# Compression chunks placed between the query and value chunks of the last mixer

### What does this kernel compute?

```python
def mixer_c(x, w_in, gate_b, cmp_pos, cmp_w1, cmp_w2, w_out, rel_bias):
    p = jnp.einsum('bsd,de->bse', x, w_in)
    q = p[..., :C_OFF_KV].reshape(Bn, S, G, J, E).transpose(0, 2, 3, 1, 4).astype(f32) * (E ** -0.5)
    kv = p[..., C_OFF_KV:C_OFF_GATE].reshape(Bn, S, 3, 2, G, E).astype(f32)
    gates = jax.nn.sigmoid((p[..., C_OFF_GATE:] + gate_b).astype(f32)).reshape(Bn, S, 3, G, J)
    ...
    def compress(t, pos, w1, w2):
        blocks = t[:, cidx] + pos[None, None, :, None, :]
        flat = blocks.transpose(0, 3, 1, 2, 4).reshape(Bn, G, n_cmp, CMP_BLOCK * E)
        return (jax.nn.gelu(flat @ w1) @ w2).astype(f32)

    k_cmp = compress(kv[:, :, 0, 0], cmp_pos[0], cmp_w1[0], cmp_w2[0])
    v_cmp = compress(kv[:, :, 0, 1], cmp_pos[1], cmp_w1[1], cmp_w2[1])
    ...
    # o_c: softmax over the 15 compressed keys; o_s and o_w: causal softmax over selected blocks and a window
        return g[0][..., None] * o_c + g[1][..., None] * o_s + g[2][..., None] * o_w
```

### What does the change do?

The order of the weight stream and of the steps changes; the operations stay the same. After the sources the keys come first, then the gates; then each query chunk is followed by one chunk of the key compression, and each value chunk by one of the first four chunks of the value compression, with the other four behind. The scores of heads 0, 1 and 2 (`c_windows`) stand behind queries 2, 3 and 7. The two PSUM banks of the values, and that of the compression, are marked as held while other banks are taken between their chunks.

```diff
@@ -121,12 +121,16 @@
     out += [moe(0)]
     w = i["c_w_in_2"][0]
     kv = w[:, D : D + 1536].reshape(D, 3, 2, 256)
-    out += [feature_chunks(kv[:, 0].reshape(D, 512)), feature_chunks(w[:, :D])]
+    out += [feature_chunks(kv[:, 0].reshape(D, 512))]
     out += [feature_chunks(kv[:, 1, 0]), feature_chunks(kv[:, 2, 0])]
-    out += [token_chunks(kv[:, 1:, 1].reshape(D, 512))]
+    q, v = feature_chunks(w[:, :D]), token_chunks(kv[:, 1:, 1].reshape(D, 512))
     w1 = [i["c_cmp_w1_2"][0, s].reshape(8, 4, 128, 256).transpose(0, 2, 1, 3).reshape(8, 128, 1024) for s in range(2)]
     w2 = padded(i["c_cmp_w2_2"][0].reshape(2, 2, 128, 128).transpose(2, 0, 1, 3).reshape(1, 128, 512))
-    out += [w1[0], w1[1][:2], w2, w1[1][2:], w2, feature_chunks(i["c_w_out_2"][0]), moe(1)]
+    for j in range(8):
+        out += [q[j : j + 1], w1[0][j : j + 1]]
+    for c in range(4):
+        out += [v[c : c + 1], w1[1][c : c + 1]] + ([w2] if c == 1 else [])
+    out += [w1[1][4:], w2, feature_chunks(i["c_w_out_2"][0]), moe(1)]
     return np.concatenate(out, axis=0)
 
 
@@ -330,6 +334,11 @@
         self.uses[bank] += 1
         self.held.add(bank)
 
+    def keep(self, keys, kept):
+
+        for key in keys:
+            (self.held.add if kept else self.held.discard)(self.of[key][0])
+
     def take(self, pe, key, bank=None):
 
         while bank is None and self.next in self.held:
@@ -1208,14 +1217,28 @@
                     wide(l, "gate", 1, c)
                     gather(l, 4 + c)
 
-            def c_in():
+            def c_src():
                 for j in range(4):
                     project(("c_src", j), x_parts if j else ht, 256, ready=(till("ln_done", KT), till("x_split", 3 * KT))[j] if j < 2 else None)
-                for j in range(8):
-                    project(("c_q", j), x_parts, 256)
+
+            def c_keys():
                 for j in range(4):
                     project(("c_k", j), x_parts, 256)
-                tokens(("c_v",), x_tok, TOK2)
+
+            def c_query(j):
+                project(("c_q", j), x_parts, 256)
+
+            def c_value(c):
+                outs = [again("c_v", i) if c else take("c_v", i) for i in range(2)]
+                banks.keep([("c_v", i) for i in range(2)], c < 3)
+                w = chunk(True)
+                for i, (lo, n) in enumerate(TOK2):
+                    dst, done = outs[i]
+                    for k in range(2):
+                        last = c == 3 and k == 1
+                        mm(dst[:, :], x_tok(2 * c + k, lo, n), columns(w, 512 * k, 512), c + k == 0, last, done if last else None)
+
+            def c_gates():
                 at = PARAMS["wcg"][0]
                 for i in range(2):
                     dst, done = take("c_gate", i)
@@ -1227,6 +1250,7 @@
                 if c == 0:
                     pe.wait_ge(sem("blocks"), s + 1)
                     take("c_hidden", s)
+                banks.keep([("c_hidden", s)], c < 7)
                 dst, done = again("c_hidden", s)
                 w = chunk()
                 for j in range(4):
@@ -1255,9 +1279,8 @@
 
             def c_windows(h):
                 g = h // 4
-                if h == 0:
-                    for key in (("c_q", 7), ("c_k", 3)):
-                        banks.await_read(pe, key)
+                for key in (("c_q", h), ("c_k", 3)):
+                    banks.await_read(pe, key)
                 for i in range(2):
                     n = 128 * i + 128
                     dst, done = take("c", h, i)
@@ -1267,6 +1290,7 @@
                 c_windows(h)
 
             def c_compressed():
+                banks.await_read(pe, ("c_q", HEADS - 1))
                 banks.await_read(pe, ("c_cmp", 0, 0))
                 dst, done = take("c_compressed")
                 for i in range(2):
@@ -1747,16 +1771,23 @@
                 follow.to(splits.first["moe", l, "last"] + 1)
                 follow.ceilings.pop(0)
 
-            def c_in():
+            def c_src():
                 for j in range(4):
                     evacuate(("c_src", j), BIN[:, j, :256], 256)
-                for j in range(8):
-                    evacuate(("c_q", j), AQ[:, j, :], 256, scale=C_SCALE)
+
+            def c_keys():
                 for j in range(4):
                     evacuate(("c_k", j), AK[:, j, :], 256)
-                follow(("c_v", "chunks"))
-                for i in range(2):
-                    evacuate(("c_v", i), AV[:, i, :], 512)
+
+            def c_query(j):
+                evacuate(("c_q", j), AQ[:, j, :], 256, scale=C_SCALE)
+
+            def c_value(c):
+                if c == 3:
+                    for i in range(2):
+                        evacuate(("c_v", i), AV[:, i, :], 512)
+
+            def c_gates():
                 for i in range(2):
                     evacuate(("c_gate", i), CG[:, i, :], 24, ACT.Sigmoid)
 
@@ -2767,9 +2798,12 @@
     for l in range(2):
         if l:
             press = lambda s_, *at: [("compress", s_, c) for c in at]
-            s += [("split_x", 1), ("c_in",), ("blocks", 0), ("blocks", 1), ("c_windows", 0), ("c_windows", 1)] + press(0, 0, 1, 2)
-            s += [("c_norm_windows", 0), ("c_norm_windows", 1)] + press(0, 3) + [("c_windows", 2)] + press(0, 4, 5, 6, 7) + [("c_norm_windows", 2), ("c_gelu", 0)]
-            s += press(1, 0) + [("c_hidden", 0)] + press(1, 1) + [("c_blocks", 0)] + press(1, 2) + [("c_compressed",)] + press(1, 3)
+            s += [("split_x", 1), ("c_src",), ("blocks", 0), ("c_keys",), ("c_gates",), ("blocks", 1)]
+            beside = {2: [("c_windows", 0)], 3: [("c_windows", 1)], 5: [("c_norm_windows", 0)], 6: [("c_norm_windows", 1)], 7: [("c_windows", 2)]}
+            for j in range(8):
+                s += [("c_query", j)] + beside.get(j, []) + press(0, j)
+            s += [("c_gelu", 0), ("c_value", 0), ("c_norm_windows", 2)] + press(1, 0) + [("c_hidden", 0), ("c_value", 1)] + press(1, 1)
+            s += [("c_blocks", 0), ("c_value", 2)] + press(1, 2) + [("c_compressed",), ("c_value", 3)] + press(1, 3)
             s += [("c_turn_windows", 0)] + press(1, 4) + [("c_turn_windows", 1)] + press(1, 5, 6) + [("c_compressed_norm",)] + press(1, 7)
             s += [("c_gelu", 1), ("c_hidden", 1), ("c_windows", 3), ("c_compressed_turn",), ("c_blocks", 1)]
             for h in range(HEADS):
```

### What did one profiled run look like?

The page is one execution under the profiler, slowest core; times in us unless marked ns, Lnnn a source line. Parts: engine busy times, 40 slices in busy tenths (PEclk is TensorE's granted clock), DMA queues, the critical chain, the costliest instruction groups (busy, mean ns, idle before and its releaser), DMA issues.

```text
span 2206.5 us, 37165 instructions
## 1 busy us (share of the span) xinstructions
PE 2064.5 (94%) x13966; PEld 1816.4 (82%) x13966; DVE 1515.7 (69%) x2359; ACT 1197.9 (54%) x1668; POOL 325.4 (15%) x203
## 2 busy tenths in 40 slices
PE   7999899999998899999997799999989879999997
PEld 6997678999998668999765798888877569888886
DVE  6994557565997467765356768888764457888876
ACT  3575625343565754444343467676654546666765
POOL 4753201010763300110000010000000001000000
PEclk9999999999998899999998899999999799999999
DMA  4543134554543314565322268899835325898883
GB/s 170 176 134 113 63 114 157 176 184 135 182 163 116 105 49 161 183 201 182 134 98 84 106 206 294 303 312 313 283 131 164 114 71 185 299 311 304 306 291 132
DMA packets 110099, 397.44 MB, mean 180 GB/s; under 512 B 12121, under 2 KB 14305, under 8 KB 109793
## 3 DMA queue, kind: packets, MB, share of 16 engines
q1 hardware_dynamic: 108864, 394.01, 53.0%
q10 hardware_dynamic: 1056, 1.06, 0.2%
HBM read 393.96 MB, written 1.06 MB: 179 GB/s over the span
## 4 chain that ended last, share of the span: by engine, by line
PE 65%; DVE 23%; ACT 6%; DMA 3%; issue 3%; SPq 0%; DVEq 0%; ACTq 0%
PE psum L581 64%; DVE psum L1843 5%; DVE W_LO L1831 3%; DMA ring<-in_weights 3%; DVE region L1836 3%; ACT W_HI L1332 1%; DVE region L1839 1%; ACT region L1341 1%; PE psum L589 1%; ACT SQ L1337 1%; ACT region L1337 1%; DVE RS L1868 1%; DVE region L1843 1%; DVE SQ L1836 1%; DVE HN L1843 1%
## 5 line engine op out<-in xcount | busy, mean ns | idle before, releaser
L1332 ACT ACTIVATE W_HI<-ring 128x1024 fp32r<-128x1024 f32 x535 | 568.6, 1063 | 371.0 <-PE psum L581 249.0
L1831 DVE TENSOR_TENSOR W_LO<-ring,W_HI 128x1024 fp32r<-128x1024 f32 x435 | 538.1, 1237 | 225.4 <-ACT W_HI L1332 213.0
L2610 POOL TENSOR_TENSOR W_LO<-ring,W_HI 128x1024 fp32r<-128x1024 f32 x100 | 247.0, 2470 | 253.7 <-ACT W_HI L1332 252.4
L581 PE MATMUL psum<-HN_HI,W_HI 128*128 128x272 f32 (+1 forms) x800 | 239.2, 299 | 0.7 <-POOL W_LO L2610 0.4
L581 PE MATMUL psum<-X_HI,W_HI 128*128 128x256 f32 x808 | 231.7, 287 | 8.7 <-DVE W_LO L1831 6.3
L581 PE MATMUL psum<-HN_HI,W_LO 128*128 128x272 f32 (+1 forms) x800 | 233.9, 292 | 0.0
L581 PE MATMUL psum<-X_LO,W_HI 128*128 128x256 f32 x808 | 227.1, 281 | 0.0
L581 PE MATMUL psum<-X_HI,W_LO 128*128 128x256 f32 x808 | 227.0, 281 | 0.0
L581 PE MATMUL psum<-HN_LO,W_HI 128*128 128x272 f32 (+1 forms) x700 | 204.6, 292 | 0.0
L1341 ACT ACTIVATE region<-psum 128x272 f32<-128x272 f32 (+13 forms) x205 | 83.2, 406 | 186.1 <-PE psum L581 177.8
L1831 DVE TENSOR_TENSOR W_LO<-SQ,W_HI 128x1024 fp32r<-128x1024 f32 x128 | 157.1, 1228 | 38.5 <-ACT W_HI L1332 34.1
(11 more groups left out here) (351 smaller groups left out, 4808.1 us busy)
## 6 DMA issues: line engine op xcount, KB each, us to landing
ring<-in_weights SPq DMA_DIRECT2D x616, 512.0 KB, 4.3
SQ<-in_weights SPq DMA_DIRECT2D x128, 512.0 KB, 4.9
XT<-in_x SPq DMA_DIRECT2D x1, 1088.0 KB, 5.1
SQ<-bias_by_distance ACTq DMA_DIRECT2D x1, 1024.0 KB, 9.7
out<-XT SPq DMA_DIRECT2D x8, 128.0 KB, 1.9
CST<-in_consts SPq DMA_DIRECT2D x1, 923.5 KB, 6.9
PAR<-in_params SPq DMA_DIRECT2D x1, 572.0 KB, 7.9
GATE<-in_consts SPq DMA_DIRECT2D x1, 192.0 KB, 6.9
```

The lines of the kernel that those rows point to most:

```text
L581: ins = nc.tensor.matmul(dst, w, x, start=start, stop=stop, skip_group_check=True)
L1332: lane(nc.scalar.activation(W_HI[:, s % SPLIT, :], ring_slot(n), ACT.Copy), split_hi)
L1831: lane(nc.vector.tensor_tensor(W_LO[:, s % SPLIT, :], ring_slot(n), W_HI[:, s % SPLIT, :].bitcast(F32), ALU.subtract), split_lo)
L2610: lane(nc.gpsimd.tensor_tensor(W_LO[:, s % SPLIT, :], ring_slot(n), W_HI[:, s % SPLIT, :].bitcast(F32), ALU.subtract), split_pool)
```

### What were the times without the change?

| what | value |
|---|---|
| median time | 2201.56 us |
| profiled execution: its own time | 2208.29 us |
| profiled execution: span | 2206.5 us |
| TensorE busy | 2064.5 us, 94% |
| VectorE busy | 1515.7 us, 69% |
| ScalarE busy | 1197.9 us, 54% |
| weights read | 393.96 MB, 179 GB/s over the span |
| one load of 512 KB, issue to landing | 4.3 us (median) |
| ScalarE's half of a split, one chunk | 1063 ns |
| the touched stage in the trace | about 1640 to 1771 us |

### What happened to the run time?

The kernel now needs 0.59% more time.

The changed kernel takes 2218.89 us (median of six runs, 2212.79 to 2227.28) beside 2203.53 us for the kernel before on the same chips (six runs, 2200.86 to 2208.8). The ratio is 1.0059 with a 95% interval of 1.0037 to 1.0080: slower, by 0.59%, or about 13 us by the ratio (the two medians lie 15.4 us apart). The profiled execution of the changed kernel took 2223.31 us, with a span of 2221.5 us.

A forecast was written before the change was run, and what follows sets the result against it. The prediction took TensorE to bound the projections and weight transfers the compression. Interleaving was to win 16 us, less 5 us for query pairs bound by transfers, net 11 us: 2190.5 us expected, between 2181 and 2200.

The forecast's parts named there:

- The sum: Over the compression and the query pairs: 16 us to win less 5 us for load-bound queries, net 11 us.
- the three early scores: Beside the queries: claimed to fill part of the 5 to 6 us that eight load-bound queries lose.
- a rival with a chance of 0.10: Query and value pairs: splits behind evacuation and softmax, 2.3 us twelve times, 28 us against 16, near 2213 us; slower 0.10.
- 16 us to be had: Compression stretch, 1700 to 1730 us: 13.7 us of full-speed work in 30 us, so about 16 us could be won.
- The projections are bound by TensorE at 2.64 us a chunk: Streaming projections: TensorE busy throughout at full clock, a split chunk of 24 matmuls takes about 2.64 us, transfers need 190 GB/s.
- A query pair is bound by its loads, 3.9 us: Query with its compression chunk: 3.2 us of TensorE, but 1.05 MB of weights take 3.9 us at 267 GB/s.
- The value pairs fit: Value chunks with compression chunks: compressed scores and hidden layer stand beside them, so they should fit; no size given.
- What follows the compression only shifts: Work behind the compression: claimed to move in time only; no size given.

### Why was the prediction wrong?

**The main cause.** The change put the softmax of the first three heads between the splits of the query chunks, on ScalarE and VectorE, which both work through their steps in order. One round of split, maxima, exponentials, evacuation and next split took 7.0 us, where a query chunk with its compression chunk takes TensorE 3.5 us at full clock. TensorE then waits for splits and for an evacuation that stand behind a softmax: 4.44 and 1.38 us before the seventh and eighth query, and 9.87 us before the first value chunk, whose second PSUM bank is the one that ScalarE has not evacuated yet because a split and head 2's maxima and exponentials come first. Together that is 15.7 us, beside 16.9 us by which the stage grew; a part would have been waited for elsewhere, and all idle time of TensorE up to the end of the compression grew by 11.8 us.

Two runs show it from both sides. With only that bank kept out of the values' hands the ratio to the kernel before fell from 1.0059 (1.0037 to 1.0080) to 1.0020 (1.0003 to 1.0037), and the wait moved to the next step that needs the same evacuation, where it was 5.41 us. With only the scores of the three heads moved behind the values it fell to 1.0028 (1.0009 to 1.0048, which overlaps with the changed kernel's interval), the waits before the seventh and eighth query went, 3.44 of the 9.87 us stayed, and the first value chunk started 18.6 us earlier. With both, it was 1.0016 (0.9995 to 1.0037), which can't be told from the kernel before, nor from the held bank alone, which suggests that the two edits win back mostly the same time. Taking the compression chunks out from between the queries, and leaving the scores there, left the time as it was (1.0058): the rounds of 8.3 and 7.0 us stayed, and new waits came for those that went.

**The step that failed.** The sum had no term for these waits. It charged the pairs for their loads alone and counted the three early scores as filling that time; splits that stand behind a softmax were left to a rival with a chance of 0.10, and the shared bank was not seen. These waits measured 15.7 us of idle TensorE. The other side of the sum, 16 us to be had, was too large as well, and with these waits put right no gain was left (1.0016); that step is taken up below.

ScalarE's exponentials of head 2 and the evacuation behind them, in its timeline of the changed kernel, show the order, behind the high half of a split whose load came late; the brackets are its waits, the second one for VectorE's maxima:

```profile
1706.14 1.06 ACT L1356 ACTIVATE W_HI<-ring 128x1024 fp32r<-128x1024 f32 x1 [4.86 <-DMA ring<-in_weights]
...
1712.22 0.40 ACT L1361 ACTIVATE MIX<-MIX,SM 128x128 f32<-128x128 f32 x1 [4.61 <-DVE SM L1870]
...
1714.54 0.38 ACT L1365 ACTIVATE region<-psum 128x256 f32<-128x256 f32 x1
```

The key compression's last chunk was done on TensorE at 1705.2 us; its evacuation of 0.38 us began at 1714.54, and TensorE went on at 1715.03. The Trainium skill, page "PSUM — Partial Sum Buffer", section "Engine vs sequencer instructions", says that the queues of ScalarE and VectorE are strict first in, first out; this trace agrees: an evacuation whose input was ready for 9 us did not pass the split and the exponentials ahead of it. The late load has a part in the wait: ScalarE could start that split only at 1706.14 us, 1 us after TensorE had stopped.

**The projections are bound by TensorE at 2.64 us a chunk: right for the kernel before, and not the term that mattered.** Fifteen chunks took 41.4 us there, 2.76 us each. A query chunk with its compression chunk was put at 3.2 us of TensorE; beside one another they took 3.50 us at full clock (2.93 and 0.57), against 3.23 us for the same two in their own rows before. The prediction had this price of alternating, some 0.27 us a pair, at nothing.

**A query pair is bound by its loads, 3.9 us: right where the softmax is out of the way.** With the scores moved away, six steps from pair to pair took 23.35 us, 3.9 us each, with 263 GB/s loaded (the prediction took 267), and ScalarE waited 2.2 to 3.0 us per split for the chunk to arrive. In the changed kernel the rounds of 7.0 us hid this. The load queue runs in order, and a plain chunk's slot is only free when TensorE has gone past it, so the load of the next split chunk stands behind it: the queue waited 79.2 us in all for TensorE (from 1640 to 1750 us). From 1660 to 1670 us, behind the gates, the loads ran at 2 GB/s.

**About 16 us could be had, of which the loads take back 5: wrong, and the reason why no gain stood against the waits.** The prediction took 30 us with 13.7 us of full-speed work and counted all the rest as a gain. In the kernel before TensorE was idle for only 8.9 us in the whole stage up to the end of the compression; the rest was low clock under cheap compression chunks. The sixteen compression chunks themselves gave back 9.0 us (8.1 us of waits and 12.9 us of busy time became 1.5 and 10.5). Against that, pauses came back beside dearer chunks. In the changed kernel the seventh query, behind a pause of 4.44 us, took 5.0 us up to its compression chunk, and the first value chunk, behind 9.87 us, took 4.4 us, where undisturbed ones took 2.9 to 3.0. With the bank held and the scores moved, TensorE was still idle for 12.4 us up to the end of the compression. That these prices add up to the missing gain is read from the traces; no run takes them one by one.

**The value pairs fit, since other work stands beside them: wrong.** From the first value chunk to the end of the compression the changed kernel took 33.4 us; in the kernel before, the values and the value compression took 32.8 us (11.1 for the four value chunks, 21.7 for the compression). With the compression's bank kept out of the values' hands, value chunks in a row took 31.4 us and value pairs 34.7 us, in one profile each; the ratios, 1.0011 and 1.0020, can't be told apart. The split of the third value chunk comes late in the pairs, by 2.50 us in the changed kernel.

**What follows the compression only shifts: nearly right.** It took 41.5 us against 40.2.

**The way to the slower side was the right one, with too low a chance.** The prediction named splits that stand behind evacuations and the softmax of the early heads, as twelve waits of 2.3 us with an end near 2213 us, and gave slower a chance of 0.10. There were four long waits and not one per pair: three for a split (4.44, 1.38 and 2.50 us, 8.3 us where 28 were named) and one for an evacuation (9.87 us), 18.2 us in all. That the measured 2218.89 us lies near the 2213 us named is in part luck, since the longest wait was not of the kind named. In the trace a lead of some chunks covers the first queries, and a round of softmax and split costs 7.0 us only where a head stands. The bank was not seen at all: it could be had from the program, by counting the eight banks through the new order of the steps.

**What stays open.** The keys and the gates stood ahead of the queries in the changed kernel and in every kernel cut from it, so no run shows what that alone costs; the traces show the gates at 5.9 us there and 4.5 us in the kernel before. Whether the query pairs alone, with the scores at a better place, win a few tenths of a per cent was not tried; with the scores moved and the bank held the query part took as long as the same work before (59.6 us without the heads' scores, some 4 us; before 62.9 us with them, counted as 74.0 us up to the end of the key compression less 11.1 us of values), within what one profile can tell.

### What carries over to other kernels?

Before moving work in among other work, write down for each helper engine the new order of its instructions, and look for pairs of engines that hand to each other in turn: one round of split, maxima, exponentials, evacuation and next split cost 7.0 us here, where the work on TensorE was 3.5 us. When accumulators are handed out in turn, count the new order through and see whose evacuation each one waits for; two edited lines were worth 0.39% here. And count what a stretch of waits is worth before moving work into it: 16 us of a 30 us stretch were hoped for here, TensorE was idle for 6.8 us of it, and the compression chunks as a whole gave back 9.0 us.

The Trainium skill, page "Perfetto Trace Analysis", section "Optimization Strategy", says that performance may be improved by interleaving regimes with different most-contended engines. Here a stretch bound by TensorE was interleaved with one bound by loads, and no kernel was faster than the one before; the best ratio was 1.0011 (0.9993 to 1.0029).

### What did the runs show of the hardware that was not expected?

What a pause costs depended here on what followed it. In the changed kernel, behind the pause of 9.87 us, the value chunk's first matmuls run at the lower of the two clock levels, 1.2 GHz (granted clock 0.50 from 1715.03 to 1718.16 us), and the last ones near the upper, 2.4 GHz (0.97 from 1718.20 to 1719.40); the timeline of TensorE shows the change within one chunk:

```profile
1715.59 0.63 PE L590 MATMUL psum<-W_LO,X_HI 128*128 128x512 f32 x1
...
1718.67 0.39 PE L590 MATMUL psum<-W_HI,X_HI 128*128 128x512 f32 x1
```

The starts of successive matmuls are 0.43 us apart at first and 0.23 us later. The granted clock is 0.83 on average from the first query to the first value chunk. The Trainium skill, page "TensorE: Matmul & The Clock Gate", section "HAM oscillation — how this bites in real kernels", describes a kernel whose waits for loads send each next group of matmuls back to the slow clock. This trace agrees, though the wait here was for an evacuation: 0.43 us against 0.23 us for the same matmul on either side of the change.

The clock fell in the gates as well, whose matmuls have 24 columns, without a pause shown: TensorE is shown busy for the whole 5.90 us, the granted clock is 0.73, and the first query behind them, at 0.60, takes 4.6 us up to its compression chunk instead of 2.9. The kernel before had such a fall too, one step later: its gates ran at 1.00 for 4.5 us, and the scores of two heads behind them at 0.62, for 4.5 us where two heads take 2.9 us at full clock. Why the fall comes in the gates in one kernel and behind them in the other is not shown.
